# Norms by token tile and half row, and matmuls of constants in TensorE's gaps

## The diff under test

- The square sums, the inverse roots, the scaling, the transposes and the split into high and low go by token tile and half row (512 of 1024 columns), each part with its own count. In the order of all engines tile 0 comes ahead of tile 1: in the output projection, in the last down products of the dense stage and in the residual additions.
- The norm's weights are loaded as one row spread over the partitions and multiplied in with the inverse root, in one VectorE instruction before the transposes. High and low parts are then taken straight from PSUM. The same row serves the experts' tokens, which GpSimd multiplied before, and the final norm.
- The gate columns are split once into high and low, and multiplied by token tile in fp32r as soon as the parts are there.
- The first products of a stage run all high parts first. The input is loaded in two parts, the first weights in halves, and other small loads come later. Dense weights go to other slots. Two of the three first low parts of expert weights are made after the tokens' low parts.
- TensorE is given fp32r matmuls of constants (512 columns each, result unused) at four places: 10, 6, 3 and 14 of them.

The core of the diff:

```diff
-    slot_of = [u % MIX for u in range(MIX_UNITS)] + [u % RING for u in range(3 * len(DCH))] + \
+    DENSE_SLOTS = [0, 3, 4, 5, 1, 2]
+    slot_of = [u % MIX for u in range(MIX_UNITS)] + [DENSE_SLOTS[u % RING] for u in range(3 * len(DCH))] + \
         [u % MIX for u in range(MIX_UNITS)]
+    TURN_BANKS = [[2, 3, 4, 6], [1, 2, 3, 4], [2, 3, 4, 6], [1, 2, 3, 4]]
...
+    GAP_NORM, GAP_DENSE, GAP_CHOICE = 10, 6, 14
...
+            for t in range(T):
+                sp.dma_start(X[:, t, :], x[0, t * P:(t + 1) * P, :]).then_inc(s_x[t], 16)
+            gate_weights(0)
+            gain_row(0)
...
-                    released[u + n] = (s_wo, 4 * l + 2 * n + 2)
+                    released[u + n] = (s_wo, 4 * l + n + 3)
...
-                pool.wait_ge(s_ss, 2 * i + 2)
-                pool.tensor_scalar(st[:, i, 1, :], st[:, i, 0, :], 1.0 / D, EPS, ALU.mult, ALU.add).then_inc(s_rms0, 1)
-                pool.wait_ge(s_rms0, i + 1)
-                pool.tensor_tensor(st[:, i, 1, :], st[:, i, 1, :], mhalf[:, 0:T], ALU.pow).then_inc(s_rms, 1)
+                for t in range(T):
+                    r = st[:, i, 1, t:t + 1]
+                    pool.wait_ge(s_ss, 4 * i + 2 * t + 2)
+                    pool.tensor_scalar(r, st[:, i, 0, t:t + 1], st[:, i, 2, t:t + 1], EPS, ALU.add, ALU.add).then_inc(s_rms0, 1)
+                    pool.wait_ge(s_rms0, T * i + t + 1)
+                    pool.tensor_tensor(r, r, mhalf[:, 0:1], ALU.pow).then_inc(s_rms, 1)
...
+                v = slice(n * HALF, (n + 1) * HALF)
+                act.activation(XN[:, t, v], X[:, t, v], ACT.Square, scale=D ** -0.5,
+                               accum_out=st[:, i, 2 * n, t:t + 1]).then_inc(s_ss, 1)
...
+            def turned_copy(i, dst, t, n):
+                act.wait_ge(s_xt, 4 * i + 2 * t + n + 1)
+                act.copy(dst[:, 4 * n:4 * n + 4, t * P:(t + 1) * P],
+                         ps[TURN_BANKS[i][2 * t + n]][:, :].rearrange("p (c t) -> p c t", c=4))\
+                    .then_inc(s_hTh if i < 2 * DEPTH - 1 else s_hT, 1)
...
+                    act.wait_ge(s_mt, T)
                     gate_up_high(0)
-                    turned_high(l, dTh, 4)
                     gate_up_high(1)
-                    for i in range(NB):
-                        act.wait_ge(s_gu, i + 1)
-                        if i >= 4:
-                            act.wait_ge(s_ht, i - 3)
-                        act.activation(SG[i % 4], ps[i % 4][:, 0:SEQ], ACT.Silu).then_inc(s_sg, 1)
+                dst = hT if l else dTh
+                for t, n in ((0, 0), (0, 1), (1, 0)):
+                    square_sum(2 * l + 1, t, n)
+                for n in range(2):
+                    turned_copy(2 * l + 1, dst, 0, n)
+                square_sum(2 * l + 1, 1, 1)
+                for n in range(2):
+                    turned_copy(2 * l + 1, dst, 1, n)
...
+                        if i == NB - 2:
+                            weights_high(1, 0)
...
+            def normalise(i, t, n, done):
+                v = slice(n * HALF, (n + 1) * HALF)
+                dve.wait_ge(s_rms, T * i + t + 1)
+                dve.wait_ge(s_gain, 16 * (i + 1))
+                dve.scalar_tensor_tensor(out=XN[:, t, v], in0=X[:, t, v], scalar=st[:, i, 1, t:t + 1], in1=gain[:, v],
+                                         op0=ALU.mult, op1=ALU.mult).then_inc(done, 1)
+            def turned_low(i, high_, low_, t, n):
+                v = (slice(None), slice(4 * n, 4 * n + 4), slice(t * P, (t + 1) * P))
+                dve.wait_ge(s_hTh, 4 * i + 2 * t + n + 1)
+                dve.tensor_tensor(low_[v], ps[TURN_BANKS[i][2 * t + n]][:, :].rearrange("p (c t) -> p c t", c=4),
+                                  high_[v].bitcast(F32), ALU.subtract).then_inc(s_hTl, 1)
...
+                for n in range(2):
+                    dve.wait_ge(s_wo, 4 * l + n + 1)
+                    add_residual(0, n)
                 if l == 0:
-                    turned_low(dTh, dTl, 4)
                     gate_up_low(1)
-                    for i in range(NB):
+                for n in range(2):
+                    normalise(2 * l + 1, 0, n, s_xn)
+                for n in range(2):
+                    dve.wait_ge(s_wo, 4 * l + n + 3)
+                    add_residual(1, n)
+                if l == 0:
+                    for n in range(2):
+                        turned_low(1, dTh, dTl, 0, n)
+                for n in range(2):
+                    normalise(2 * l + 1, 1, n, s_xn)
+                if l == 0:
+                    for n in range(2):
+                        turned_low(1, dTh, dTl, 1, n)
...
-            for q in range(SPLIT):
-                piece_low(0, q)
+            piece_low(0, 0)
...
             tokens_low(0)
+            for q in range(1, SPLIT):
+                piece_low(0, q)
...
+            def keep_running(bank, n):
+                for _ in range(n):
+                    pe.matmul(ps[bank][:, :].rearrange("p (c s) -> p c s", c=2), identr[:, :],
+                              NM[:, :].unsqueeze(1).to_broadcast([P, 2, 2 * P]), start=True, stop=True)
+            def turn(i, t, n):
+                pe.wait_ge(s_xn, 4 * i + 2 * t + n + 1)
+                for c in range(4):
+                    ins = pe.transpose(ps[TURN_BANKS[i][2 * t + n]][:, c * P:(c + 1) * P],
+                                       XN[:, t, (4 * n + c) * P:(4 * n + c + 1) * P], ident[:, :])
+                ins.then_inc(s_xt, 1)
...
+            def gate_products(l):
+                pe.wait_ge(s_hTh, 8 * l + 4)
+                pe.wait_ge(s_wgl, l + 1)
+                for t in range(T):
+                    v = slice(t * P, (t + 1) * P)
+                    for k in range(KD):
+                        pe.matmul(ps[7][:, t * 32:(t + 1) * 32], hTh[:, k, v], WG2[:, l, k, :], start=(k == 0), stop=False,
+                                  skip_group_check=True)
+                    pe.wait_ge(s_hTl, 8 * l + 2 * t + 2)
+                    for k in range(KD):
+                        ins = pe.matmul(ps[7][:, t * 32:t * 32 + 16], hTl[:, k, v], WG2[:, l, k, 0:16], start=False,
+                                        stop=(k == KD - 1), skip_group_check=True)
+                ins.then_inc(s_gp, 1)
...
+                if l:
+                    keep_running(0, GAP_DENSE)
+                for t in range(T):
+                    for n in range(2):
+                        turn(2 * l, t, n)
+                gate_products(l)
                 project(l, 0)
                 project(l, 1)
...
-                for n in range(2):
-                    for t in range(T):
-                        pe.wait_ge(s_me if t == 0 else s_me1, l + 1)
+                for t in range(T):
+                    pe.wait_ge(s_me if t == 0 else s_me1, l + 1)
+                    for n in range(2):
                         for k in range(4):
+                            if (t, n, k) == (1, 1, 2):
+                                turn(2 * l + 1, 0, 0)
+                                turn(2 * l + 1, 0, 1)
                             ins = pe.matmul(ps[4 + 2 * n + t][:, :], mixT[:, k, t * P:(t + 1) * P], wo[n][:, k, :],
                                             start=False, stop=(k == 3))
                         ins.then_inc(s_wo, 1)
                 if l == DEPTH - 1:
-                    pe.wait_ge(s_res, 12)
                     pe.matmul(ps[0][:, 0:2], ident[:, :], UO[:, 0:2], start=True, stop=True).then_inc(s_used, SPLIT)
-                turn(2 * l + 1)
+                    router_logits(0)
+                keep_running(0, (GAP_NORM, GAP_NORM // 3)[l])
+                for n in range(2):
+                    turn(2 * l + 1, 1, n)
...
+                    def first_gate_up():
+                        pe.wait_ge(s_hTh, 8)
+                        for r in range(2):
+                            o = ps[0][:, r * SEQ:(r + 1) * SEQ]
+                            pe.wait_ge(s_guh, r + 1)
+                            for k in range(KD):
+                                pe.matmul(o, guh[:, 0, r, k, :], dTh[:, k, :], start=(k == 0), stop=False)
+                            pe.wait_ge(s_gul, 1)
+                            for k in range(KD):
+                                pe.matmul(o, gul[:, 0, r, k, :], dTh[:, k, :], start=False, stop=False)
+                            pe.wait_ge(s_hTl, 8)
+                            for k in range(KD):
+                                ins = pe.matmul(o, guh[:, 0, r, k, :], dTl[:, k, :], start=False, stop=(k == KD - 1))
+                        ins.then_inc(s_gu, 1)
...
-            for t in range(T):
-                pe.wait_ge(s_hT, 4 * (2 * DEPTH - 1) + 2 * t + 2)
-                for k in range(KD):
-                    ins = pe.matmul(ps[7][:, t * NE:(t + 1) * NE], hT[:, k, t * P:(t + 1) * P], RW[:, k, :],
-                                    start=(k == 0), stop=(k == KD - 1))
-            ins.then_inc(s_lg, 1)
+            router_logits(1)
+            keep_running(4, GAP_CHOICE)
```

(102 more changed lines are left out.)

249 lines of the change are left out of this document (109 added, 140 removed).

## The computation

```python
for l in range(DEPTH):
    h = rmsnorm(x, attn_norm[l])
    (hq, hf, hi, hg, mq, mk, mv, mi, mf, mo, fq, fk, fv, ff) = jnp.split(h @ w_in[l], split_idx, axis=-1)
    ...
    mix = jnp.concatenate([o_hg.astype(x.dtype), o_ml.astype(x.dtype), o_fx.astype(x.dtype)], axis=-1)
    x = x + mix @ w_out[l]
    h = rmsnorm(x, ffn_norm[l])
    if l % 2 == 0:
        x = x + swiglu(h, dense_w_gate[j], dense_w_up[j], dense_w_down[j])
    else:
        x = x + moe_swiglu(h, router[j], moe_w_gate[j], moe_w_up[j], moe_w_down[j])
return rmsnorm(x, final_norm)
```

## The kernel as it stood

| | before |
| --- | --- |
| median of 3 runs | 1543.16 us |
| profiled execution, its own time | 1543.67 us |
| its span | 1541.9 us |
| PE busy | 1483.8 us (96%) |
| DVE busy | 1168.9 us (76%) |
| ACT busy | 952.1 us (62%) |
| mean granted TensorE clock | 0.979 |

### Its profile

One profiled execution on the slowest core, in us unless ns is written; L12 is line 12 of the kernel. 1 busy time (PEld: TensorE's weight loads), 2 busy tenths in 40 slices (PEclk: granted clock), 3 DMA queues, 4 the chain that ended last, 5 costly groups with the idle time before them and its releaser, 6 DMA issues.

```text
span 1541.9 us, 21140 instructions
## 1 busy us (share of the span) xinstructions
PE 1483.8 (96%) x8043; PEld 1259.7 (82%) x8043; DVE 1168.9 (76%) x921; ACT 952.1 (62%) x851; POOL 155.8 (10%) x127
## 2 busy tenths in 40 slices
PE   7999799997999979999999999999999999999997
PEld 6998499997999658888888888888888888888876
DVE  4783354544587268888888888888889888888896
ACT  4454244443445227777777777777777777777764
POOL 4221000000031125000000000000000000000380
PEclk9999899999899969999999999999999999999999
DMA  8431685544333069999999999999999999999993
GB/s 264 165 110 56 220 312 191 191 132 142 110 110 130 36 231 356 386 378 372 395 379 375 395 369 369 394 378 371 394 372 372 395 380 363 397 387 356 399 390 117
DMA packets 211929, 448.66 MB, mean 291 GB/s; under 512 B 12900, under 2 KB 37032, under 8 KB 211880
## 3 DMA queue, kind: packets, MB, share of 16 engines
q1 hardware_dynamic: 210728, 443.79, 79.0%
q0 software_dynamic: 1152, 4.19, 0.7%
HBM read 433.80 MB, written 14.16 MB: 291 GB/s over the span
## 4 chain that ended last, share of the span: by engine, by line
PE 92%; DVE 4%; ACT 2%; issue 1%; DMA 0%; POOL 0%; DVEq 0%; POOLq 0%; ACTq 0%
PE bank L1446 27%; PE bank L1448 27%; PE bank L1447 27%; PE bank L1674 2%; PE bank L1661 2%; DVE low L1286 2%; PE bank L1758 2%; PE bank L1500 1%; PE bank L1572 1%; ACT XN L741 1%; PE bank L1455 0%; PE bank L1745 0%; PE bank L1539 0%; PE bank L1529 0%; PE bank L1556 0%
## 5 line engine op out<-in xcount | busy, mean ns | idle before, releaser
L1286 DVE TENSOR_TENSOR low<-raw,high 128x2048 fp32r<-128x2048 f32 x336 | 777.9, 2325 | 107.9 <-ACT high L942 107.6
L942 ACT CAST high<-raw 128x2048 fp32r<-128x2048 f32 x336 | 644.0, 1917 | 180.5 <-PE bank L1448 180.5
L1446 PE MATMUL bank<-high,xeh 128*128 128x512 f32 x896 | 353.8, 395 | 2.1 <-DVE low L1286 2.1
L1448 PE MATMUL bank<-high,xel 128*128 128x512 f32 x896 | 349.5, 390 | 0.0
L1447 PE MATMUL bank<-low,xeh 128*128 128x512 f32 x896 | 348.9, 389 | 0.0
L1446 PEld LDWEIGHTS bank<-high,xeh 128*128 128x128 f32 x896 | 168.3, 188 | 36.4 <-DVE low L1286 3.0
L1448 PEld LDWEIGHTS bank<-high,xel 128*128 128x128 f32 x896 | 168.2, 188 | 35.8
L1447 PEld LDWEIGHTS bank<-low,xeh 128*128 128x128 f32 x896 | 168.4, 188 | 33.7
L1446 PE MATMUL bank<-high,hdh 128*128 128x512 f32 x448 | 175.3, 391 | 1.5 <-DVE low L1286 1.5
L1448 PE MATMUL bank<-high,hdl 128*128 128x512 f32 x448 | 174.4, 389 | 0.0
L1447 PE MATMUL bank<-low,hdh 128*128 128x512 f32 x448 | 174.4, 389 | 0.0
(11 more groups left out here) (304 smaller groups left out, 2075.2 us busy)
## 6 DMA issues: line engine op xcount, KB each, us to landing
raw<-in_moe_w_gate_dram SPq DMA_DIRECT2D x112, 1024.0 KB, 7.6
raw<-in_moe_w_up_dram SPq DMA_DIRECT2D x112, 1024.0 KB, 8.0
raw<-in_moe_w_down_dram SPq DMA_DIRECT2D x112, 1024.0 KB, 7.6
ring<-in_w_in_dram SPq DMA_DIRECT2D x10, 2048.0 KB
dring<-in_dense_w_gate_dram SPq DMA_DIRECT2D x5, 2048.0 KB
dring<-in_dense_w_up_dram SPq DMA_DIRECT2D x5, 2048.0 KB
dring<-in_dense_w_down_dram SPq DMA_DIRECT2D x5, 2048.0 KB
ring<-in_w_in_dram SPq DMA_DIRECT2D x8, 1024.0 KB
```

The source lines that it names most:

```text
L942: act.copy(high[:, q % SPLIT, :], raw[:, q % RAW, :]).then_inc(s_hi, 1)
L1286: dve.tensor_tensor(low[:, q % SPLIT, :], raw[:, q % RAW, :], high[:, q % SPLIT, :].bitcast(F32), ALU.subtract).then_inc(s_lo, 1)
L1446: pe.matmul(o, xh, wh, start=first, stop=False)
L1448: return pe.matmul(o, xl, wh, start=False, stop=last)
```

## Forecast, written ahead of the run

The prediction took TensorE, busy for 96% of the span, to bound the kernel, with four seams to shorten. Its terms, 6 + 7 + 11 + 8 = 32 us, less 1 handed back, gave 1512 us, range 1503 to 1523.

## Measured

| | before | after |
| --- | --- | --- |
| median | 1543.63 us (4 runs, 1541.53 to 1544.26) | 1516.43 us (4 runs, 1512.54 to 1517.73) |
| span of the profiled execution | 1541.9 us | 1515.8 us |
| mean granted TensorE clock | 0.979 | 0.992 |

The account below looks back on a forecast made before the run.

Parts of the forecast that it names:

- The start: Before the first projection: gate products in fp32r, by tile and after a shorter chain, start it near 16 us, 6 us less.
- The norm before the dense stage: Seam before the dense stage: tile 0's chain under tile 1's output products, no weight pass after the transposes; 7 us in all.
- The 1 us counted for the clock: Seam before the dense stage: 1 us more from a higher TensorE clock, beside 6 us from the shorter chain.
- Dense stage to layer 1: Seam between dense stage and layer 1: idle time, gate products and clock together give 11 us.
- The wait for the norm: Between dense stage and layer 1: half of TensorE's idle time goes, 5 us.
- The gate products: Before layer 1's projection: the gate products give 3 us.
- the clock's 3 us: Between dense stage and layer 1: a higher TensorE clock gives 3 us.
- The router: Between layer 1 and the experts: fewer low parts before the logits and a router at full clock give 8 us.
- The two low parts counted at 5.9 us: At the router: one low part instead of three before the logits takes 5.9 of VectorE's 8.85 us off the path.
- The 1 us taken off: Whole kernel: 1 us handed back, mostly by matmuls of constants where they outlast a gap.
- The way to a slower kernel: Expert stage: one low part ahead, not three; TensorE lacks 0.15 us at 336 pieces, costing 50 us: 1561 us; slower: 0.03.

## Review

### Why the prediction was right, and where it missed

The measured time, 1516.43 us, is 4.4 us above the predicted 1512, inside the range of 1503 to 1523. That the sum came so close is partly luck: the 6 us counted for the start didn't come, 2.3 of 11 were missing before layer 1, and 4.3 more than counted came at the dense stage and the router.

Main cause of the gain: VectorE's passes between the norm and the next large product no longer stand in TensorE's way. They are the multiplication by the norm's weights after the transposes, the first low parts of the weights and two of the three first low parts of expert weights. In the seam before the dense stage they and the tokens' low part were 7.1 us of VectorE behind the scaling, and the seam shrank by 7.2. Together with them came an order of the first products that needs the tokens' low part last. With these passes and the ordinary order put back all at once, and all else of the change kept, the kernel took 1538.58 us, and 22.2 of the 27.2 us were gone. The tile order works on the same waits, so that the shares overlap and don't add up: with the norms after the output projections on whole tokens it took 1527.03 us (10.6 us back, 3.1 of them, by its trace, because matmuls of constants then outlasted their gap). The constants are the smallest part: without them it took 1521.36 us, and in the kernel before, alone, they brought 1.8 us.

Step by step:

- **The start was to begin its first projection near 16 us, 6 us sooner. This step failed.** It began at 22.14 us for 22.17. The prediction took the fp32r gate products for cheaper than the fp32 ones. Each fp32r product, though, loads its own 128 columns of tokens, and splitting doubled the number of products: 32 in 6.85 us, 0.214 us each, where the fp32 ones had 32 records in 6.82 us, measured the same way. Also TensorE, idle until 11 us, runs at half speed there. With 18 matmuls of constants put ahead, from 4.47 us on, the same gate products took 3.60 us and the first projection began at 17.88. And the new row of norm weights came late: the scaling waited for it until 10.07 us, though its issue was given at 2.79; loaded first, it brought the projection to 21.23 us and the time to 1516.70. The Trainium skill, page "TensorE: Matmul & The Clock Gate", section "LDWEIGHTS (loading the stationary operand)", says that a weight load's time goes with the columns of the stationary operand; by its figure, an estimate for 128 columns is 107 ns. The trace agrees: at full speed in layer 1, 24 gate products of 16 or 32 moving columns took 2.70 us, 0.113 us each, and at half speed 0.214. The same page of the Trainium skill, section "What's actually happening", has an idle TensorE start at 1.2 GHz until activity releases it, and with the 18 constants the trace agrees as well. Without them the trace differs: TensorE worked from 10.97 us on, with one wait of 0.67 us, and its products were still at half speed at 25 us and at full speed only at 27. The measurement decides: activity as such didn't release the clock soon, and why it took so long isn't shown.
- **The norm before the dense stage was to give 7 us.** The seam went from 12.58 to 5.42 us. With it the dense stage shrank by 2.5 us, and the mixer ahead grew by 0.87 us for tile 0's transposes. The step was right in its main term. The 1 us counted for the clock isn't owed to the ten constants: tile 1's 8 transposes took 1.32 us with them and without them (16 had taken 3.67), and the first dense products still ran at half speed both times (8 in 2.00 us from 180.09). Of the dense stage's 2.5 us, 2.1 are two waits for low parts, of 1.1 and 1.0 us, that are gone; the prediction had no term for them.
- **Dense stage to layer 1 was to give 11 us; the term was mis-sized by 2.** The seam gave 8.7 us (18.63 to 9.91). The wait for the norm gave more than its 5 us: what TensorE didn't spend on transposes or gate products fell from 9.4 to 3.2 us. The gate products gave 1.9 us and not 3 (5.90 to 4.04, from their first start to the projection's), and the clock's 3 us came as 0.7 in the transposes. The gate products' share is the clock's too, for the fp32 ones were as quick at full speed: 9 of them stand in the first 0.95 us of their 5.90, before the clock fell. It fell again after the change: from 377.7 us on, still within the gate products, TensorE was slow again, and in the 7.5 us after 379.18 the granted clock was 0.62, with TensorE busy all the time.
- **The router was to give 8 us.** It gave 9.6 (29.52 to 19.90). Up to the choice of experts it gave 8.6 us (from the last output product to the start of the routing 9.35 us, for 17.95 before the change), and behind it 1.0. The two low parts counted at 5.9 us, as even shares of 8.85, were 4.4: the middle one of the three had taken 4.45 us for 2.28, and with three low parts but without GpSimd's multiplication of the experts' tokens they took 6.70. Tile 0's logits under the norm of tile 1 were not named; without the tile order the 9.35 us became 14.3.
- **The 1 us taken off** for what is handed back came as 0.7 us in experts and tail. Part of it is one wait of 0.55 us for the second low part at 553.85 us.
- **The way to a slower kernel**, an expert stage short of low parts at every piece, didn't come: TensorE's waits for low parts came to 3.5 us in 4 waits from 620 us to the end after the change and 3.6 before. The 0.15 us at each piece stands in no run.

With 0.0 in place of 6 at the start, 9.7 (with the dense stage) in place of 7, 8.7 in place of 11 and 9.6 in place of 8, the sum is 28.0 us. The mixers took 1.6 us more in layer 0 and 0.3 less in layer 1, the experts and the tail 0.7 more: 26.0 us, against 26.1 between the two spans.

### What to carry to other kernels

Read each seam between large products for the engine whose work ends last, and take whole passes off that engine (fold a factor into an earlier instruction, do work that needs no result of the seam before it or after the first product has begun); this brought most of the gain, and a finer grain came second. A higher mean clock of TensorE is worth only what it takes off a chain that TensorE itself holds up: matmuls of constants raised it from 0.979 to 0.990 for 1.8 us, and once their gap had moved they delayed real work by 3.1 us. Count small products by their number and by the engine's speed at that place, not by their moving columns.

### What the runs showed of the hardware beyond that

- The recorded granted clock stands at 1.00 from 0 to 30 us, while products with 256 moving columns began 0.21 us apart at 24 to 25.7 us and 0.12 us apart at 30 us. At the start the durations tell the speed, not the record.
- A low part on VectorE of 2.28 us took 4.45 while GpSimd multiplied (its own second multiplication took 4.45 us, too, for 2.37). The multiplication ended at 561.22 us and the low part 2.1 us later, about its own 2.28, as if the two had taken turns. The changed kernel shows the same where GpSimd scales and adds the experts' results: from 1434 to 1472 us 13 low parts took 2.99 us each on average, and from 1380 to 1420 us, with GpSimd idle, 16 took 2.29. Work moved to GpSimd to relieve VectorE can so slow what VectorE keeps.
- TensorE slowed down while busy throughout. In layer 1 the last 8 gate products took 1.34 us (377.69 to 379.03) and the 8 before 0.89.
- A row of 4 KB spread over 128 partitions, issued at 2.79 us behind the input and the gate weights, was there only at 10.07 us. Issued first, it was no longer what the scaling waited for, but the input's first tile was ready 1.9 us later.
